# A hybrid encoder layer: w_in by column chunks, the norm's weight in the tokens, and exp and tanh in the recurrence

### What does this kernel compute?

```python
u = rms_norm(h, norm1_g)                       # x * rsqrt(mean(x*x) + eps) * g
proj = u @ w_in                                # 1024 x 1792
xr, yr, q, k, v = split(proj, [512, 1024, 1536, 1664])
xc = causal_depthwise_conv(xr, conv_w, conv_b)
r = sigmoid(xc @ w_rg + b_rg); i = sigmoid(xc @ w_ig + b_ig)    # 8 blocks of 64
log_a = -8 * r * softplus(-lam);  a = exp(log_a)
gated = sqrt(-expm1(2 * log_a)) * (i * xc)
h_t = a_t * h_{t-1} + gated_t
rnn = h_t * gelu(yr)
att = sliding_window_attention(q, k, v, sinks)
h = x + concat(rms_norm(rnn), rms_norm(att)) @ w_out
h = h + mixture_of_experts(rms_norm(h)); out = rms_norm(h)
```

### What was edited?

- w_in is loaded by chunks of 128 columns in the order in which they are projected, into six staging tiles; a chunk of q comes as two pieces of 64 columns. TensorE waits for each chunk of the first group by itself, and ScalarE splits chunks between its other work of the first group.
- The norm's weight is multiplied into the tokens, in the operation that scales them (g1 is now a row, copied to all partitions), and no longer into w_in.
- Both sigmoids of the gates and that of gelu become tanh, sigmoid(z) = (1 + tanh(z/2))/2, with the halves folded into biases, scales and later operations.
- The decay a is computed by an exponential into ao; the recurrence uses 1 + a where it had the reciprocal.
- The table of the attention's bias is made at the start of VectorE's work and not after the splitting. Semaphores that only counted DMA starts are now one, `begun`.

```diff
@@ semaphores and staging tiles @@
-        stage = [t[:].rearrange("p c t -> p (c t)") for t in (rr, ig, t1, xc)]
+        NSTAGE = 6
+        stage = [t[:].rearrange("p c t -> p (c t)").rearrange("p (k n) -> p k n", k=KD)
+                 for t in (rr, ig, t1, xc, yg, ao)]
...
+        def pieces_of(m):
+
+            if 2 <= m < 2 + G:
+                return [(slice(64 * v, 64 * v + 64), Q0 + (v * G + (m - 2)) * HD) for v in range(KV)]
+            return [(slice(0, P), chunk_at(m))]
@@ SyncE @@
-            for b in range(4):
-                stage_w(b, b, FIRST)
-            for b in range(4):
-                w_lo_done.wait(sp, 0, b + 1)
-                stage_w(4 + b, b, FIRST)
-            with sp.Fori(2, 4) as n:
-                for b in range(4):
-                    w_lo_done.wait(sp, n, b - 3)
-                    sp.sem_inc(stores_begun.sem, 1)
-                    stage_w(n * 4 + (b - KD), b, REST)
+            sp.dma_start(g1[:], norm1_g[0].partition_broadcast(P)).then_inc(g1_in.sem, 16)
+            for m in range(NCH):
+                w_lo_done.wait(sp, 0, m - NSTAGE + 1)
+                stage_w(m)
@@ TensorE @@
             def project(g, m):
+                if isinstance(g, int):
+                    w_lo_done.wait(pe, 0, m + 1)
                 proj_taken.wait(pe, g, m - 1)
...
-            pe.wait_ge(w_lo_done.sem, KD)
...
-                    pe.wait_ge(w_lo_done.sem, 2 * KD)
@@ ScalarE @@
-            def split_hi(n, b, k, dst, src):
-                return a.activation(dst(w_hi, k), src(b), ACT.Copy, scale=g1[:, bass.ds(k, 1)])
+            def split_hi(m):
+                w_staged[m % NSTAGE].wait(a, 0, staged_by(m))
+                w_hi_done.by(a.activation(w_chunk(w_hi, m), stage[m % NSTAGE], ACT.Copy))
...
+            for m in range(5):
+                split_hi(m)
...
-                a.activation(rr[:, c], gt[:, 0], ACT.Sigmoid, bias=brg[:, c:c + 1])
-                gates_taken.by(a.activation(ig[:, c], gt[:, 1], ACT.Sigmoid, bias=big[:, c:c + 1]))
-
-            def gelu_sigmoid(g):
+                a.activation(rr[:, c], gt[:, 0], ACT.Tanh, bias=brg[:, c:c + 1], scale=0.5)
+                gates_taken.by(a.activation(ig[:, c], gt[:, 1], ACT.Tanh, bias=big[:, c:c + 1], scale=0.5))
+
+            def gelu_tanh(g):
                 gelu_poly.wait(a, g, 1)
-                gelu_sig.by(a.activation(t1[:], t1[:], ACT.Sigmoid, scale=2 * GELU_K * GELU_C))
+                gelu_sig.by(a.activation(t1[:], t1[:], ACT.Tanh, scale=GELU_K * GELU_C))
 
             def decay(g):
 
                 gates_taken.wait(a, g, RC)
+                a_stored.wait(a, g, 0)
                 for c in range(RC):
-                    ins = a.activation(rr[:, c], rr[:, c], ACT.Tanh, scale=sp4[:, c:c + 1])
+                    a.activation(ao[:, c], rr[:, c], ACT.Exp, bias=spn[:, c:c + 1], scale=spn[:, c:c + 1])
+                for c in range(RC):
+                    ins = a.activation(rr[:, c], rr[:, c], ACT.Tanh, bias=sph[:, c:c + 1], scale=sph[:, c:c + 1])
                 s_done.by(ins)
...
@@ -470,16 +463,29 @@
             def group(g):
                 first = isinstance(g, int)
                 take(g, 0, vT[:, CHUNK:])
-                if not first:
-                    gelu_sigmoid(g - 1)
+                if first:
+                    a.wait_ge(lambda_abs.sem, 1)
+                    a.activation(lb[:], la[:], ACT.Exp, scale=-1.0).then_inc(lambda_exp.sem, 1)
+                    split_hi(5)
+                    split_hi(6)
+                else:
+                    gelu_tanh(g - 1)
                 take(g, 1, kT[:, CHUNK:])
-                if not first:
+                if first:
+                    split_hi(7)
+                    split_hi(8)
+                else:
                     decay_root(g - 1)
                 take(g, 2, qT[:, 0], scale=HD ** -0.5)
                 for j in range(TJ):
+                    if first:
+                        split_hi(9 + 2 * j)
+                        split_hi(10 + 2 * j)
                     square_x(g, j)
                     take(g, 3 + j, qT[:, 1 + j], scale=HD ** -0.5)
                 rms(g)
+                if first:
+                    split_hi(13)
                 take(g, 5, qT[:, 3], scale=HD ** -0.5)
@@ VectorE @@
-                    x_scaled.by(v.tensor_scalar(xt[:, j], xt[:, j], rstd[:, j:j + 1], None, ALU.mult))
+                    x_scaled.by(v.scalar_tensor_tensor(out=xt[:, j], in0=xt[:, j], scalar=rstd[:, j:j + 1], in1=g1[:],
+                                                       op0=ALU.mult, op1=ALU.mult))
...
+            def split_lo(m):
+                w_hi_done.wait(v, 0, m + 1)
+                w_lo_done.by(v.tensor_tensor(w_chunk(w_lo, m), stage[m % NSTAGE], w_chunk(w_hi, m).bitcast(F32),
+                                             ALU.subtract))
...
             def recur(g):
 
                 gelu_sig.wait(v, g, 1)
-                gelu_done.by(v.tensor_tensor(yg[:], yg[:], t1[:], ALU.mult))
-                gates_taken.wait(v, g, RC)
-                step.step(v.tensor_tensor(ig[:], ig[:], xc[:], ALU.mult))
+                gelu_done.by(v.scalar_tensor_tensor(out=flat(yg), in0=flat(t1), scalar=1.0, in1=flat(yg),
+                                                    op0=ALU.add, op1=ALU.mult))
+                s_done.wait(v, g, 1)
+                chained(v.scalar_tensor_tensor(out=flat(ig), in0=flat(ig), scalar=1.0, in1=flat(xc),
+                                               op0=ALU.add, op1=ALU.mult))
+                chained(v.scalar_tensor_tensor(out=flat(xc), in0=flat(ao), scalar=1.0, in1=flat(rr),
+                                               op0=ALU.add, op1=ALU.mult))
+                step.step(v.tensor_scalar(xc[:], xc[:], -1.0, 1.0, ALU.mult, ALU.add))
                 sqrt_done.wait(v, g, 1)
-                chained(v.tensor_scalar(rr[:], rr[:], 1.0, None, ALU.add))
-                chained(v.reciprocal(rr[:], rr[:]))
-                step.step(v.tensor_scalar(xc[:], rr[:], 2.0, -1.0, ALU.mult, ALU.add))
-                chained(v.tensor_tensor(t1[:], t1[:], rr[:], ALU.mult))
-                chained(v.scalar_tensor_tensor(out=ig[:].rearrange("p c t -> p (c t)"),
-                                               in0=t1[:].rearrange("p c t -> p (c t)"), scalar=2.0,
-                                               in1=ig[:].rearrange("p c t -> p (c t)"),
+                chained(v.scalar_tensor_tensor(out=flat(t1), in0=flat(ao), scalar=1.0, in1=flat(t1),
+                                               op0=ALU.add, op1=ALU.mult))
+                chained(v.scalar_tensor_tensor(out=flat(ig), in0=flat(t1), scalar=0.5, in1=flat(ig),
                                                op0=ALU.mult, op1=ALU.mult))
                 for c in range(RC):
                     step.step(v.tensor_tensor_scan(rr[:, c], xc[:, c], ig[:, c], carry[:, c:c + 1],
@@ -636,8 +650,8 @@
                 step.wait(v)
                 chained(v.tensor_copy(carry[:], rr[:, :, TOK - 1]))
                 gelu_done.wait(v, g, 1)
-                a_stored.wait(v, g, 0)
-                rnn_done.by(v.tensor_tensor(ao[:], rr[:], yg[:], ALU.mult))
+                rnn_done.by(v.scalar_tensor_tensor(out=flat(ao), in0=flat(rr), scalar=0.5, in1=flat(yg),
+                                                   op0=ALU.mult, op1=ALU.mult))
```

More of the change, by code:

```diff
@@ L108, in product3, with project_and_mix @@
     return pe.matmul(out, w_hi, x_hi, start=False, stop=last)
-def project_and_mix(nc, x, norm1_g, w_in, conv_w, conv_b, w_rg, b_rg, w_ig, b_ig, lru_lambda, attn_sinks, mixT):
+def project_and_mix(nc, begun, x, norm1_g, w_in, conv_w, conv_b, w_rg, b_rg, w_ig, b_ig, lru_lambda, attn_sinks, mixT):
     with ExitStack() as ctx:
@@ L143, in project_and_mix @@
         ident = sb("ident", [P, P])
-        g1 = sb("g1", [P, KD])
+        g1 = sb("g1", [P, D])
         cw, cb = sb("cw", [P, CONV, RC]), sb("cb", [P, RC])
@@ L147, in project_and_mix @@
         la, lb, lc, ld, le = (sb(n, [P, RC]) for n in ("la", "lb", "lc", "ld", "le"))
-        sp4 = sb("sp4", [P, RC])
+        sp4, sph, spn = (sb(n, [P, RC]) for n in ("sp4", "sph", "spn"))
         sink, neg_sink = sb("sink", [P, HEADS]), sb("neg_sink", [P, HEADS])
@@ L161, in project_and_mix, with chunk_at, w_chunk, staged_by @@
         NCH = D_IN // P
-        FIRST, REST = slice(Q0, D_IN), slice(0, Q0)
-        def w_cols(w, k, m):
[L167 to L184, removed]
+        def chunk_at(m):
+            if m < 2:
+                return (V0, K0)[m]
+            if m < 2 + G:
+                return Q0 + (m - 2) * P
+            return (m - 2 - G) * P
+        def w_cols(w, k, m):
+            return w[:, k, chunk_at(m):chunk_at(m) + P]
+        def w_chunk(w, m):
+            return w[:, :, chunk_at(m):chunk_at(m) + P]
+        def pieces_of(m):
+            if 2 <= m < 2 + G:
+                return [(slice(64 * v, 64 * v + 64), Q0 + (v * G + (m - 2)) * HD) for v in range(KV)]
+            return [(slice(0, P), chunk_at(m))]
```

(110 more changed lines are left out.)

### What did one profiled run look like?

The page is one execution under the profiler, slowest core; times in us unless marked ns, Lnnn a source line. Parts: engine busy times, 40 slices in busy tenths (PEclk is TensorE's granted clock), DMA queues, the critical chain, the costliest instruction groups (busy, mean ns, idle before and its releaser), DMA issues. The chain is left out here.

```text
span 2596.4 us, 47219 instructions
## 1 busy us (share of the span) xinstructions
PE 2165.6 (83%) x13933; PEld 1871.7 (72%) x13934; DVE 1481.4 (57%) x2589; ACT 1256.6 (48%) x2380; POOL 483.7 (19%) x428
## 2 busy tenths in 40 slices
PE   3999999999999948999999659899999999998000
PEld 3998899898899836788888547778777777876000
DVE  5675667776667755666666543434444344443667
ACT  5555555555555534455455334444544454453333
POOL 2000000000000011322222222222223223231553
PEclk9999999999999978999999869999999999999555
DMA  4100110100010125334334267766767566662998
GB/s 150 34 33 32 36 53 32 40 32 32 32 57 32 40 71 165 139 137 144 139 145 145 81 210 247 263 208 205 244 233 242 188 228 232 225 218 104 346 357 333
DMA packets 214814, 382.08 MB, mean 147 GB/s; under 512 B 29505, under 2 KB 146241, under 8 KB 214786
## 3 DMA queue, kind: packets, MB, share of 16 engines
q1 hardware_dynamic: 185826, 284.95, 31.3%
q0 software_dynamic: 24352, 80.02, 9.6%
q10 hardware_dynamic: 4608, 16.78, 1.6%
HBM read 263.68 MB, written 118.02 MB: 147 GB/s over the span
## 5 line engine op out<-in xcount | busy, mean ns | idle before, releaser
L106 PE MATMUL proj<-u_hi,w_lo 128*128 128x256 f32 x1792 | 524.2, 293 | 57.4 <-ACTq L422 28.4
L107 PE MATMUL proj<-u_lo,w_hi 128*128 128x256 f32 x1792 | 507.1, 283 | 0.0
L108 PE MATMUL proj<-u_hi,w_hi 128*128 128x256 f32 x1792 | 506.9, 283 | 0.0
L106 PEld LDWEIGHTS proj<-u_hi,w_lo 128*128 128x128 f32 x1792 | 343.4, 192 | 77.9 <-issue 53.4
L107 PEld LDWEIGHTS proj<-u_lo,w_hi 128*128 128x128 f32 x1792 | 343.7, 192 | 1.2
L108 PEld LDWEIGHTS proj<-u_hi,w_hi 128*128 128x128 f32 x1792 | 343.6, 192 | 0.0
L106 PE MATMUL gu<-gu_hi,x_lo 128*128 (+1 forms) x680 | 280.6, 413 | 10.0 <-DVE gu_lo L1536 6.9
L108 PE MATMUL gu<-gu_hi,x_hi 128*128 (+1 forms) x680 | 272.0, 400 | 0.0
L107 PE MATMUL gu<-gu_lo,x_hi 128*128 (+1 forms) x680 | 272.0, 400 | 0.0
L1384 POOL DMA_INDIRECT xg<-u_rows,idx x88 | 86.0, 978 | 622.6 <-DMA idx<-lists 604.7
L817 POOL MEMSET zeros<- 128x1056 int32 x1 | 1.0, 978 | 947.0 <-POOLq L114 947.0
(11 more groups left out here) (287 smaller groups left out, 4762.6 us busy)
## 6 DMA issues: line engine op xcount, KB each, us to landing
y_rows<-ys SPq DMA_DIRECT2D x84, 512.0 KB
gu_raw<-in_w_gate SPq DMA_DIRECT2D x32, 1024.0 KB, 5.6
gu_raw<-in_w_up SPq DMA_DIRECT2D x32, 1024.0 KB, 8.1
dn_raw<-in_w_down SPq DMA_DIRECT2D x32, 1024.0 KB, 10.1
xt<-in_x SPq DMA_DIRECT2D x34, 512.0 KB, 4.6
mt<-mixT SPq DMA_DIRECT2D x34, 512.0 KB, 4.5
x_tile<-in_x SPq DMA_DIRECT2D x34, 512.0 KB, 5.1
h_rows<-h_tile SPq DMA_DIRECT2D x32, 512.0 KB, 2.6
```

Of the source, the lines that this page charges most:

```text
L106: pe.matmul(out, w_lo, x_hi, start=first, stop=False)
L107: pe.matmul(out, w_hi, x_lo, start=False, stop=False)
L108: return pe.matmul(out, w_hi, x_hi, start=False, stop=last)
```

### What were the times without the change?

| | |
|---|---|
| time before, median of 3 | 2601.48 us (2597.71 to 2604.17) |
| span of the profiled execution | 2596.4 us |
| TensorE busy | 2165.6 us (83%) |
| VectorE busy | 1481.4 us (57%) |
| ScalarE busy | 1256.6 us (48%) |
| TensorE busy, 280 to 900 us | 590.23 of 620 us |
| VectorE / ScalarE busy, 280 to 900 us | 416.79 / 344.20 us |
| granted TensorE clock, 280 to 900 us | 1.00 |
| from one projection's exit to the next (k at 439.80, q at 442.68 us) | 2.9 us |

### What happened to the run time?

Change in run time: -1.8%.

| | before | after |
|---|---|---|
| time, median of 4 executions | 2599.6 us (2596.88 to 2604.17) | 2553.23 us (2549.84 to 2555.83) |
| ratio | | 0.9819, 95% interval 0.9805 to 0.9833 |
| span of the profiled execution | 2596.4 us | 2548.1 us |

A forecast was written before the change was run, and what follows sets the result against it. The prediction took TensorE to bound this stage. It summed 11 us at the start, 27 us in the groups and 4 us at the last recurrence to 42 us saved, giving 2559 us, range 2543 to 2580.

The forecast's parts named there:

- Two waits with two causes: In each group, TensorE's waits of 1.0 us for ss and 0.8 us for the gates' buffer both go.
- condition that exp and tanh share a table: On ScalarE: if both share one table set, the 1.28 us load before the gates' activations goes, with the 0.8 us wait.
- The four exponentials: On ScalarE in each group: four more exponentials take 1.7 us and end before TensorE needs the first bank.
- 27 us for the groups: Steady groups: 1.8 us of TensorE's waits saved in each of 15 groups, 27 us in all.
- 0.7 us for scaling by the norm's weight: On VectorE in steady groups: scaling grows by 0.7 us, within a net 5.3 us less ahead of the late ss.
- The first projection near 18 us: Stage start: v's chunk is split right after the tokens, so projection starts near 18 us, up to 24.7 us earlier.
- The start's 11 us: First group, following the loads: seventh projection starts near 50 us in place of 61.5, counted as 11 us saved.
- a q chunk was counted at 5.8 us: Loading of w_in at the start: each of four q chunks, in 256-byte pieces, takes twice today's 2.9 us.
- 4 us for the last recurrence: Stage's end, where the last recurrence runs alone: shorter by 6 less 2, 4 us.
- The strongest way to slower: Exp and tanh in different sets, small pieces loading at a third of today's rate: about 2612 us; slower given 0.02 to 0.03.

### Why the kernel became faster, and which steps of the prediction held

The main cause is the new recurrence: it took away two short waits of TensorE in each of 15 groups of 256 tokens. Put alone into the kernel before, it brought the group from 55.83 to 53.78 us and the time to 2560.58 us (ratio 0.9878, 0.9851 to 0.9905), against 2553.23 us for the whole change (0.9819, 0.9805 to 0.9833). The stage's end moved 36.8 us by it alone, and 45.7 us with all parts. Most of the rest came from the new order of loading w_in, which with the recurrence of before ended the first group 9.6 us earlier.

**Two waits with two causes, forecast at 1.8 us a group: the mechanism held.** The prediction said that VectorE's reciprocal of 6.55 us makes the softmax's first step late (1.0 us), and that a table load of 1.28 us ahead of the gates' sigmoids makes the gates' buffer late (0.8 us). Tanh for the sigmoids with the reciprocal kept took away only the second wait: 55.10 us a group, 2583.44 us. With the reciprocal back in the kernel after, only the first came back, at 2.1 us, and the time was 2612.52 us. With only a table change back in the kernel after, the second came back, 0.9 us, and not the first; 0.2 us at the first bank came with it, and the time was 2576.04 us. The prediction's condition that exp and tanh share a table held: the trace has two loads a group where it had three, and none between the decay's exponentials and its tanh. The four exponentials took 2.1 us and not the 1.7 counted for them; as forecast, TensorE does not wait for the first bank. By the Trainium skill, ScalarE activation tables: per-element evaluation and per-set limits, section What a function is on this engine, two functions in one set need no switch and two in different sets are one load of 1283 ns apart; the trace agrees, with 1.28 us at each of the loads that are left.

**27 us for the groups: measured 30.8.** The two waits are 26.5 us of idle time, as forecast. The other 4.3 us are busy time of TensorE at the same matmuls and clock, 0.29 us a group, which the prediction left out. The traces show it as lost overlap. In an unbroken run the matmuls of a projection start 0.12 us apart and last 0.28; behind a wait, which counts from the end of the last one, the first cannot overlap it and the second starts 0.21 us later. That is 0.26 to 0.27 us beyond waits of 0.24, 0.99, 1.07 and 2.06 us alike, and 0.07 us beyond the wait at the gates.

**0.7 us for scaling by the norm's weight: a term mis-sized.** It went from 1.42 us for both tiles, in an operation with one tensor, to 2.48 us in one with two: 1.06 us. In the change it costs nothing, since VectorE now waits 3.08 us for the scores. Without the exponentials it costs much: the new start with the old recurrence was slower than the kernel before, 2613.98 us (ratio 1.0067, 1.0046 to 1.0088), although its first group ended 9.6 us earlier. The wait for the softmax's step grew from 1.0 to 2.1 us, and in 9 of the 15 groups the granted clock fell besides. With the reciprocal put back into the kernel after it fell in 13 of 15: behind a wait of 2.15 us it went from 1.00 to 0.54 for 3.6 us, which cost 1.5 us a group. By this the exponentials are worth 59 us beside the new scaling (2612.52 against 2553.23 us) and only 23 us beside the old one (2583.44 against 2560.58 us); at the stage's end it is 60.0 and 26.8 us. The prediction did not see that dependence, which does not touch its sum, as no such wait is left.

**The first projection near 18 us: this step failed.** It started at 23.26 us. The prediction saw that ScalarE splits five chunks before it empties a bank, but not that the credit for both banks stands behind these splittings too. With the credit moved ahead of them the first projection started at 19.97 us, where its own data held it, and in that one execution the first group ended 4.0 us earlier.

**The start's 11 us: close, but partly by luck.** The first group ended 9.9 us earlier, and the seventh projection started at 53.27 us in place of 62.24, for a forecast of near 50 in place of 61.5. But the term that was to hold the group was not there: a q chunk was counted at 5.8 us, and the second and third came 2.4 us apart. What held it instead was not forecast. The next group's tokens are queued behind all 14 chunks, and ScalarE stood 9.2 us waiting for them before it emptied the next bank, 7.4 us of it on TensorE's path. Behind this wait the sixth projection's matmuls started 0.21 us apart for 4.4 us, at half the clock. So 19.5 us gained at the first projection became 9.9 us: one term was too long, two waits and the lower clock were missing, and the errors nearly cancelled.

**4 us for the last recurrence: measured 5.0.** The reciprocal's 6.55 us are gone from a stretch in which TensorE has nothing to do.

**The strongest way to slower did not occur.** It needed two more table loads a group and pieces of w_in at a third of the old rate; the loads are fewer, the q chunks, made of such pieces, came 2.4 us apart, and the first group ended earlier. The predicted 2559 us, in 2543 to 2580, stands against 2553.23 us: start 11 us forecast for 9.9 measured, groups 27 for 30.8, end 4 for 5.0.

### What carries over to other kernels?

On an engine that is busy two thirds of the time, look for the one chain that ends in a wait of the bounding engine, and count only what lies in it: here 6.55 us of a reciprocal, beside the short scaling, were worth a wait of 1.0 us a group (1.3 us with the lost overlap), and the rest became slack, which then paid for a longer scaling. Judge two parts of a change together when they share such slack: the new start with the longer scaling made the kernel slower by 0.7% alone, and beside the new recurrence it brought the time from 2560.58 to 2553.23 us. A first use is held by whatever stands ahead of it in its engine's queue, the semaphore that grants a free buffer included, so read that order as well as the data.

### What did the runs show of the hardware?

Lengthening TensorE's wait from 1.1 to 2.1 us, once in a group of 55 us, cost 2.4 us a group, more than twice the difference. After the longer wait the granted clock was 0.54 for 3.6 us and matmuls of 256 columns started 0.21 us apart, the 1.2 GHz level; then 0.12 us again, the 2.4 GHz level. In 13 of 15 groups of one run the clock so fell to a mean of 0.97; with this, 23.1 us of busy time came on top of 32.1 us of waiting. A wait of 2.1 us was not enough by itself: in 2 of the 15 groups of that run, and in 6 of 15 of the run with the new start and the old recurrence, the clock stayed at 1.00 behind it. After waits of 0.9, 1.0 and 1.1 us, in three kernels, it stayed at 1.00 in every group. A fall does not always cost what it adds in busy time: 1.5 us a group in the first of these runs, 0.7 us in the second, where the slower TensorE no longer had to wait for the gates. The Trainium skill, TensorE: Matmul & The Clock Gate, Part 1, says that "the default state is throttled, and activity releases the throttle"; the trace agrees, with the two levels and the return to the upper one while matmuls ran back to back.

VectorE took 6.55 us for the reciprocal of 128 x 1024 float32 elements, where an operation with a scalar took 0.69 us and one with two tensors 1.22 us.
